# Lent weight slots, two output tiles per bank after attention, three unnormalised up tiles and four open down tiles in a two-layer encoder

### What is the reference?

```python
# layer 0: chunked band attention; layer 1: chunked gMLP; each is followed by a gated ConvFFN
def conv_ffn(h, hist, w_up, conv_w, conv_b, w_down):
    a = h @ w_up                                   # 1024 -> 2 * 2816
    full = concatenate([hist, a], axis=1)
    c = conv_b + sum(full[:, j:j + T] * conv_w[j] for j in range(3))
    gate, val = split(c, 2, axis=-1)
    return (silu(gate) * val) @ w_down             # 2816 -> 1024

for i in range(2):
    h = rms_norm(x, ln_mix[i])
    if i == 0:
        q, k, v = split(h @ w_qkv, 3)              # 16 heads of 64
        x = x + softmax(q k^T / 8 + bias, band of 9 chunks of 64) v @ w_o
    else:
        u, v = split(gelu(h @ w_in), 2)
        v = rms_norm(v, v_gain)
        x = x + (u * (w_s v + b_s)) @ w_out
    h = rms_norm(x, ln_ffn[i])
    x = x + conv_ffn(h, ...)
y = rms_norm(x, ln_final)
```

### What does the change do?

- Four raw slots are lent: w_o units 4 to 7 are loaded into memory that later holds four `b_hi` slots. The first up units take the `b_raw` slots that these four had, in the order of `RAW_ORDER`, and their splits stand earlier in the programs of ScalarE and VectorE.
- The w_o product puts its first four output tiles two to a bank; six tiles instead of five are begun ahead of the last head pair, one of them between the two transposes of that pair's first heads.
- Three instead of two pairs of up tiles use the unnormalised x. The second unit of the third pair, which was whole, is now split, in both layers. The multiplication by 1/rms is one instruction for a pair of tiles.
- Four instead of three down tiles are opened before any of them takes its third part.
- In the norm inside the gMLP, VectorE adds up the squares one split earlier in its program, and TensorE's sum over them stands one weight unit later. The sums of two norms go to other banks.

```diff
@@ -65,7 +65,7 @@
 UNITS = U_DOWN1 + DOWN_UNITS
 DOWN_PARTS = [(0, 8), (8, 16), (16, FT)]
 
-DOWN_FIRST = 3
+DOWN_FIRST = 4
 DOWN_LEAD = 4
 DOWN_ORDER = [(d, part) for d in range(DOWN_FIRST) for part in range(2)] + [(d, 2) for d in range(DOWN_FIRST)] + [
     (d, part) for d in range(DOWN_FIRST, KT) for part in range(3)]
@@ -89,8 +89,17 @@
 U_WIDE = U_GO + 2
 
 
+LENT = 4
+AT_LENT = RING_B + EXTRA
+RAW_ORDER = (1, 5, 6, 7, 8, 2, 0, 3, 4)
+
+
 def raw_slot(n):
 
+    if U_UP0 - LENT <= n < U_UP0:
+        return AT_LENT + n - U_UP0 + LENT
+    if U_UP0 <= n < U_GV:
+        return RAW_ORDER[(n - U_UP0) % RING_B]
     if n < U_WIDE:
         return slot_of(n)
     j = (n - U_WIDE) % (RING_B + EXTRA)
@@ -131,7 +140,7 @@
     for first, every in ((U_UP0, WHOLE_EVERY[0]), (U_UP1, WHOLE_EVERY[1])):
         j, g = divmod(n - first, 2)
         if 0 <= j < FT:
-            return j >= 2 and g == 1 and j % every == every - 1
+            return j >= 3 and g == 1 and j % every == every - 1
     return False
 
 
@@ -218,7 +227,9 @@
             return local.enter_context(nc.sbuf_tensor(*alloc))
 
         b_raw = [here(f"b_raw{i}", [P, 1024], F32) for i in range(RING_B - RING_A)]
-        b_hi = [here(f"b_hi{i}", [P, 1024], F32R) for i in range(RING_B - RING_A)]
+        b_hi = [here(f"b_hi{i}", [P, 1024], F32R) for i in range(RING_B - RING_A - LENT)]
+        lent = region(*((f"lent{i}", [P, 1024], F32) for i in range(LENT)))
+        b_hi += [here(f"b_hi{i}", [P, 1024], F32R) for i in range(RING_B - RING_A - LENT, RING_B - RING_A)]
         b_lo = [here(f"b_lo{i}", [P, 1024], BF16) for i in range(RING_B - RING_A)]
 
         rs = here("rs", [P, N0], F32)
@@ -241,10 +252,10 @@
         u = here("u", [P, KT, N1], F32)
         v_rs = here("v_rs", [P, 2], F32)
 
-    w_raw, w_hi, w_lo = a_raw + b_raw + extra_raw, a_hi + b_hi, a_lo + b_lo
-
-
-    raw_in = [sem(f"raw_in{i}") for i in range(RING_B + EXTRA)]
+    w_raw, w_hi, w_lo = a_raw + b_raw + extra_raw + lent, a_hi + b_hi, a_lo + b_lo
+
+
+    raw_in = [sem(f"raw_in{i}") for i in range(AT_LENT + LENT)]
     hi_made, lo_dve, lo_pool, unit_used = sem("hi_made"), sem("lo_dve"), sem("lo_pool"), sem("unit_used")
 
     def unit_source(n):
@@ -278,9 +289,9 @@
                 sp.wait_ge(unit_used, before + 1)
             else:
                 wait_lo(sp, before)
-        if n >= U_WO and RING_A <= raw_slot(n) < RING_B:
+        if n >= U_WO and (RING_A <= raw_slot(n) < RING_B or raw_slot(n) >= AT_LENT):
             sp.wait_ge(unit_used, U_WO)
-        if raw_slot(n) >= RING_B:
+        if RING_B <= raw_slot(n) < AT_LENT:
             sp.wait_ge(unit_used, U_GU + 2)
         sp.dma_start(w_raw[raw_slot(n)][:, :width], src).then_inc(raw_in[raw_slot(n)], 16)
 
@@ -665,28 +676,29 @@
                 if j == len(blocks) - 1:
                     mm.then_inc(pv_done, 1)
 
-    WO_BANKS = (4, 0, 1, 2, 3, 5, 6, 4)
-    WO_EARLY = 5
-    WO_PACE = 2
-    UP_READY = 6
+    WO_PLACES = ((4, 0), (4, 1), (0, 0), (0, 1), (1, 0), (2, 0), (3, 0), (5, 0))
+    WO_EARLY = 6
+    UP_READY = 7
 
     def wo_pe(pe, d, pairs):
 
         n = U_WO + d
         pe.wait_ge(raw_in[raw_slot(n)], 16 * loads_to(n))
         pe.wait_ge(gaps, 1)
-        pe.wait_ge(o_out, pairs[-1] + 1)
+        bank, side = WO_PLACES[d]
         for k in pairs:
-            mm = pe.matmul(psum[:, WO_BANKS[d], :N0], w_raw[raw_slot(n)][:, k * P:(k + 1) * P],
-                           o_full[:, k, :], start=k == 0, stop=k == PAIRS - 1)
+            pe.wait_ge(o_out, k + 1)
+            mm = pe.matmul(psum[:, bank, side * N0:(side + 1) * N0], w_raw[raw_slot(n)][:, k * P:(k + 1) * P],
+                           o_full[:, k, :], start=k == 0 and side == 0, stop=k == PAIRS - 1,
+                           skip_group_check=True)
         return mm
 
     def wo_rest_pe(pe):
         for d in range(KT):
-            if d == KT - 1:
-                pe.wait_ge(wo_out, 1)
             wo_pe(pe, d, range(PAIRS - 1, PAIRS) if d < WO_EARLY else range(PAIRS)).then_inc(unit_used, 1)
-            norm0.sums(pe, {4: (0, 1), 5: (2,), 6: (3, 4), 7: (5,)}.get(d, ()))
+            norm0.sums(pe, {5: (0, 1), 6: (2, 3), 7: (4, 5)}.get(d, ()))
+
+        pe.wait_ge(wo_out, 4)
 
     def attention_pe(pe):
         for r in range(3):
@@ -705,23 +717,25 @@
             turn_pe(pe, 4 * p)
             if more:
                 proj_pe(pe, p + 1, 1)
+            else:
+                wo_pe(pe, 1, range(PAIRS - 1))
             turn_pe(pe, 4 * p + 1)
             if more:
                 scores_pe(pe, 2 * p + 1)
                 proj_pe(pe, p + 1, 2)
             else:
                 pe.wait_ge(max_done, ITEMS - 1)
-                wo_pe(pe, 1, range(PAIRS - 1))
+                wo_pe(pe, 2, range(PAIRS - 1))
             weigh_pe(pe, 2 * p)
             turn_pe(pe, 4 * p + 2)
             if not more:
-                wo_pe(pe, 2, range(PAIRS - 1))
+                wo_pe(pe, 4, range(PAIRS - 1))
             turn_pe(pe, 4 * p + 3)
             if not more:
                 pe.wait_ge(max_done, ITEMS)
-                wo_pe(pe, 3, range(PAIRS - 1))
+                wo_pe(pe, 5, range(PAIRS - 1))
         weigh_pe(pe, 2 * PAIRS - 1)
-        wo_pe(pe, 4, range(PAIRS - 1))
+        wo_pe(pe, 3, range(PAIRS - 1))
 
     O_PIECES = ((0, GAP0, 0), (GAP0, NQ, GAP0 + 2))
 
@@ -779,8 +793,10 @@
             exponentials(act, 4 * p + 3)
             if more:
                 proj_high(act, p + 1, 2)
+            else:
+                splits.up_to(U_UP0 + 1)
             copy_turned(act, 4 * p + 2)
-        splits.up_to(U_UP0 + 1)
+        splits.up_to(U_UP0 + 2)
         attended(act, PAIRS - 1)
 
     def maxima(dve, m):
@@ -887,6 +903,7 @@
             self.hl, self.b, self.x_ready, self.late = hl, b, x_ready, late
 
         gather = 0
+        bank = NORM_BANK
 
         def squares(self, act, d):
             self.x_ready(act, d)
@@ -910,14 +927,14 @@
                     continue
                 if self.gather and d == self.gather:
                     pe.wait_ge(n_sum, self.at + d)
-                    pe.matmul(psum[:, NORM_BANK, :self.n], ones[:, :], gathered[:, :self.n], start=True, stop=False)
+                    pe.matmul(psum[:, self.bank, :self.n], ones[:, :], gathered[:, :self.n], start=True, stop=False)
                 pe.wait_ge(n_sq, self.at + d + 1)
-                pe.matmul(psum[:, NORM_BANK, :self.n], ones[:, :], sq[:, d % SQUARES, :self.n], start=d == 0,
+                pe.matmul(psum[:, self.bank, :self.n], ones[:, :], sq[:, d % SQUARES, :self.n], start=d == 0,
                           stop=d == KT - 1).then_inc(n_sum, 1)
 
         def sums_beside(self, pe, d):
 
-            if d >= 2:
+            if d >= 2 and self.bank == NORM_BANK:
                 self.sums(pe, [d - 2])
 
         def last_sums(self, pe):
...
@@ -1028,6 +1045,9 @@
             self.squares(act, d)
             act.activation(normed[:, d, :self.n], self.x[:, d, :], ACT.Copy, scale=gains[:, g:g + 1]).then_inc(y_gain, 1)
 
+        def last_sums(self, pe):
+            self.sums(pe)
+
         def act_after(self, act):
             self.squares(act, KT - 1)
             g = self.gain * KT + KT - 1
...
@@ -1074,14 +1094,14 @@
 
     up_low, up_sum, up_scaled, up_gap, up_tail = (
         sem("up_low"), sem("up_sum"), sem("up_scaled"), sem("up_gap"), sem("up_tail"))
-    LATE = 2
+    LATE = 3
     conv2, conv1, conv0, silu_done, prod_done = (
         sem("conv2"), sem("conv1"), sem("conv0"), sem("silu_done"), sem("prod_done"))
     act_hi, act_lo, act_bf = sem("act_hi"), sem("act_lo"), sem("act_bf")
     tails_out = sem("tails_out")
     UP = 2 * FT
     UP_BANKS = (0, 2, 4, 6)
-    DOWN_BANKS = (4, 5, 6)
+    DOWN_BANKS = (4, 5, 6, 7)
 
     own_made, own_spread = sem("own_made"), sem("own_spread")
     OWN_BESIDE = 4
@@ -1153,10 +1173,10 @@
                 self.up_pe(pe, i).then_inc(unit_used, 1)
             m = self.m
             for i, (d, part) in enumerate(DOWN_ORDER):
-                unit, bank = self.down0 + i, DOWN_BANKS[d % 3]
+                unit, bank = self.down0 + i, DOWN_BANKS[d % 4]
                 lo, hi = DOWN_PARTS[part]
-                if part == 0 and d >= 3:
-                    pe.wait_ge(down_out, KT * self.layer + d - 2)
+                if part == 0 and d >= 4:
+                    pe.wait_ge(down_out, KT * self.layer + d - 3)
                 if part == 0 and d in (0, 2):
                     free = self.at + FT - 3 + d // 2
                     pe.wait_ge(conv0, 2 * free)
@@ -1236,9 +1256,7 @@
                     dve.tensor_tensor(t[:, :k, :], t[:, :k, :], a_low[:, c % 2, :k, :n], ALU.add).then_inc(up_sum, 1)
                 if j < LATE:
                     dve.wait_ge(up_sum, c + 1)
-                    for g in range(2):
-                        mm = dve.tensor_tensor(t[:, g, :], t[:, g, :], rs[:, :n], ALU.mult)
-                    mm.then_inc(up_scaled, 1)
```

(30 more changed lines are left out.)

### What did one profiled run look like?

One profiled execution on the slowest core, in us unless ns is written; L12 is line 12 of the kernel. 1 busy time (PEld: TensorE's weight loads), 2 busy tenths in 40 slices (PEclk: granted clock), 3 DMA queues, 4 the chain that ended last, 5 costly groups with the idle time before them and its releaser, 6 DMA issues.

```text
span 592.7 us, 11754 instructions; the slowest of 8 cores (585.8 to 592.7 us)
## 1 busy us (share of the span) xinstructions
PE 567.3 (96%) x4390; PEld 490.4 (83%) x4390; DVE 445.7 (75%) x960; ACT 371.5 (63%) x789; POOL 40.0 (7%) x79
## 2 busy tenths in 40 slices
PE   5999998999999998989999999999899999999995
PEld 3565577888888887969999999799897999999895
DVE  4753236887878865489999999973787779998994
ACT  6533144656656454669778886762673868888782
POOL 0240001221212210000000000001000000000000
PEclk9999999999999999979999999899989999999999
DMA  8492332342333436495666667794959989998921
GB/s 237 135 269 55 106 108 73 106 121 86 112 98 104 121 81 209 118 326 184 257 219 214 213 216 254 227 320 150 332 177 303 338 297 300 321 305 279 316 93 39
DMA packets 35112, 115.88 MB, mean 196 GB/s; under 512 B 4688, under 2 KB 5872, under 8 KB 34928
## 3 DMA queue, kind: packets, MB, share of 16 engines
q1 hardware_dynamic: 31168, 102.46, 53.6%
q0 software_dynamic: 3696, 12.52, 7.1%
q10 hardware_dynamic: 192, 0.15, 0.1%
HBM read 113.20 MB, written 1.92 MB: 194 GB/s over the span
## 4 chain that ended last, share of the span: by engine, by line
PE 76%; DVE 10%; ACT 6%; DMA 4%; issue 3%; DVEq 0%; ACTq 0%; SPq 0%
PE psum L454 10%; PE psum L1138 9%; PE psum L1129 8%; PE psum L854 7%; PE psum L1143 5%; PE psum L456 4%; PE psum L503 4%; PE psum L504 4%; PE psum L502 4%; PE psum L858 3%; PE psum L646 3%; PE psum L663 3%; PE psum L625 3%; DVE b_lo L297 3%; PE psum L1382 3%
## 5 line engine op out<-in xcount | busy, mean ns | idle before, releaser
L297 DVE TENSOR_TENSOR a_lo<-a_raw,a_hi 128x1024 bf16<-128x1024 f32 (+2 forms) x61 | 64.3, 1068 | 51.6 <-ACT a_hi L292 51.4
L292 ACT ACTIVATE a_hi<-a_raw 128x1024 fp32r<-128x1024 f32 (+2 forms) x61 | 56.1, 937 | 41.2 <-PE psum L504 31.4
L297 DVE TENSOR_TENSOR b_lo<-b_raw,b_hi 128x1024 bf16<-128x1024 f32 (+1 forms) x57 | 66.2, 1185 | 2.7 <-ACT b_hi L292 2.7
L454 PE MATMUL psum<-gx,a_hi 128*128 128x384 f32 (+1 forms) x384 | 65.1, 321 | 0.0
L454 PEld LDWEIGHTS psum<-gx,a_hi 128*128 128x128 f32 x384 | 58.9, 189 | 4.2 <-issue 3.3
L1205 ACT ACTIVATE conv_t<-psum,taps 128x194 f32<-128x194 f32 (+1 forms) x88 | 38.1, 483 | 32.2 <-DVE psum L1256 32.2
L292 ACT ACTIVATE b_hi<-b_raw 128x1024 fp32r<-128x1024 f32 (+1 forms) x57 | 57.0, 1031 | 2.0 <-DMA b_raw<-in_w_g 1.1
L1138 PE MATMUL psum<-h_hl,b_hi 128*128 128x392 f32 (+1 forms) x296 | 56.5, 332 | 0.0
L1266 DVE SCALAR_TENSOR_TENSOR conv_t<-psum,taps,conv_t 128x194 f32<-128x194 f32 (+1 forms) x176 | 55.8, 379 | 0.0
L502 PE MATMUL psum<-a_hi,gx 128*128 128x512 f32 x90 | 52.1, 579 | 0.0
L1138 PEld LDWEIGHTS psum<-h_hl,b_hi 128*128 128x128 f32 x296 | 46.7, 188 | 0.4 <-DVE conv_t L1266 0.2
(11 more groups left out here) (213 smaller groups left out, 1191.5 us busy)
## 6 DMA issues: line engine op xcount, KB each, us to landing
b_raw<-in_w_up SPq DMA_DIRECT2D x49, 512.0 KB, 6.8
a_raw<-in_w_up SPq DMA_DIRECT2D x24, 512.0 KB, 7.0
a_raw<-in_w_kq SPq DMA_DIRECT2D x16, 512.0 KB, 3.6
b_raw<-in_w_down SPq DMA_DIRECT2D x16, 512.0 KB, 5.7
extra_raw<-in_w_up SPq DMA_DIRECT2D x15, 512.0 KB, 5.6
b_raw<-in_w_g SPq DMA_DIRECT2D x13, 512.0 KB, 8.9
a_raw<-in_w_down SPq DMA_DIRECT2D x12, 512.0 KB, 6.0
a_raw<-in_w_v SPq DMA_DIRECT2D x16, 256.0 KB, 5.6
```

Of the source, the lines that this page charges most:

```text
L292: act.activation(w_hi[s][:, :width], w_raw[r][:, :width], ACT.Copy).then_inc(hi_made, 1)
L297: engine.tensor_tensor(w_lo[s][:, :width], w_raw[r][:, :width], w_hi[s][:, :width], ALU.subtract)\
L454: pe.matmul(out, weights(n, k)[0], gx[:, part, k, cols], start=part == 0 and k == 0, stop=False)
```

### How long did it take before?

| | |
|---|---|
| time, median of 3 runs | 594.23 us (593.26 to 595.18) |
| profiled execution | 594.47 us, span of its slowest core 592.7 us |
| spans of cores 0 to 7 | 592.7, 587.1, 591.9, 586.2, 585.8, 591.3, 586.6, 591.1 us |
| granted clock of cores 0 to 7 | 0.986, 0.997, 0.993, 0.998, 0.997, 0.991, 0.998, 0.989 |
| busy on core 0 | PE 567.3 us (96%), DVE 445.7 (75%), ACT 371.5 (63%) |
| chain of waits, by engine | PE 76%, DVE 10%, ACT 6%, DMA 4%, issue 3% |

### What happened to the run time?

Run time stayed within half a per cent, up by 0.24%.

The changed kernel takes 596.09 us against 594.36 us (medians of 20 executions each): a ratio of 1.0024, with a 95% interval of 1.0015 to 1.0033. It is slower by about 1.4 us, and 7.2 us above the forecast of 588.9 us. Both medians include executions in which one die ran at a much lower clock; the ratio leaves these out.

The account below looks back on a forecast made before the run. TensorE was taken to bound the kernel, with its idle time and lower clock to be saved. Terms of 2 + 1 + 2.5 + 0.3 + 0.5 = 6.3 us, less 1, gave 588.9 us, range 585.0 to 592.8.

Parts of the forecast that it names:

- The extra split tile adds VectorE work and changes TensorE little: 0.: Up stage, third late pair: its added split was counted as VectorE work that changes TensorE little, 0 us.
- Of the 3.4 us lost to the lower clock at the start of the up stage, 2.5 us were to come back on the slow cores.: After the stalls, core 0 has 0.83 of the clock over 20 us; about 2.5 of 3.4 us return on slow cores.
- less 1 us for the slowest of eight: Whole kernel: 1 us discounted from the summed 6.3 us because the slowest of eight cores counts.
- Nothing stands between the x tiles: First up tile: first up units split before the w_o tiles end, so 2 of 2.3 us waiting return.
- 1 us of the 1.1 us for which TensorE waits for a copied transpose in the last head pair.: Last head pair: 1 us of core 0's 1.1 us wait for a copied transpose comes back.
- The fourth open down tile is worth little: Down stage: TensorE arrives with other work done but meets the same eighth-unit split; lower clock mostly stays; 0.3 us.
- The prediction's strongest objection: Down tiles: VectorE cannot follow the earlier start, stalls and clock falls return, about 594.5 us; chance of slower 0.06.
- 2.1 us for the gathered squares vanishes, VectorE's parts of x come next in line: Gathered squares: the 2.1 us wait vanishes, but VectorE's parts of x come next, so 0.5 us.
- The sum.: Whole kernel: 2 + 1 + 2.5 + 0.3 + 0.5 = 6.3 us saved, of which 1 us was discounted.

Follow-up runs that it names:

- the filled wait: Changed kernel with products that nothing reads added on TensorE ahead of its wait for the eighth down unit, 8 in layer 0, 11 in layer 1; median 610.3 us.

### Why was the prediction wrong?

**What the measured outcome comes from.** The kernel became 1.4 us slower because two parts of the change cost more than the rest brought: the third late up pair (a third pair of up tiles multiplied with the unnormalised x, which gives VectorE one more weight unit to split and one more pair to scale) and the fourth open down tile. With the lent slots, the two output tiles per bank and the earlier splits alone the kernel is faster than before, at a ratio of 0.9963 (0.9950 to 0.9976), about 2.2 us. The two parts turn this into a loss: with both undone and all else in place the ratio is 0.9958 (0.9946 to 0.9970), with both in place 1.0024 (1.0015 to 1.0033), a difference of 3.9 us. Undoing the third pair alone gives 0.9970 (0.9957 to 0.9983), 3.2 us; undoing the fourth tile alone gives 0.9984 (0.9972 to 0.9996), 2.4 us. The intervals do not tell which is the larger. Added alone to the kernel with neither they cost 1.5 and 0.7 us, 2.2 us in all against 3.9 us together. That difference of 1.7 us is an estimate with an uncertainty of about 1.4 us, from the four intervals.

**"The extra split tile adds VectorE work and changes TensorE little: 0."** This is the step that failed worst. The forecast started from "TensorE bounds the kernel" and took VectorE's added work as free. But the length of the up stage of layer 0 follows VectorE. The third pair adds a split of 1.22 us, a scaling of 0.57 us and 0.21 us on a sum, 2.0 us in all; VectorE's busy time in the stage went from 94.8 to 96.7 us, and the stage from 103.4 to 105.1 us, on each of the eight cores. On a core at full clock 1.3 us of this is TensorE waiting for VectorE's convolution, a wait that is absent with two late pairs. TensorE's granted clock shows the same from the other side. In the changed kernel one core ran this stage at a clock of 1.00 and another at 0.98 with 3.4 us at half clock in it, and both took 105.1 us. In the one profile of each kernel, the four cores that had run the stage in 103.3 to 103.5 us before were the ones that lost. The slowest core of before had taken 106.2 us, so on it the stage gave back 1.1 us, where 2.8 us were to be had.

**Of the 3.4 us lost to the lower clock at the start of the up stage, 2.5 us were to come back on the slow cores.** Four cores of before had a fall of the clock there and took 105.3 to 107.2 us in that stage; with the lent slots, the two tiles per bank and the earlier splits alone they take 103.4 us, so about 2 to 4 us were there to gain, as forecast. But the clock was not the way: seven of eight cores still fall to half the clock between 252.6 and 256.1 us, at no cost. And the four cores that had no fall before (103.3 to 103.5 us) gained almost nothing but the 0.7 us ahead of the stage, where the forecast gave the whole kernel the slow cores' gain, less 1 us for the slowest of eight.

**"Nothing stands between the x tiles", so that 2 us of the 2.3 us for which TensorE waits at the first up tile go.** Wrong, and the diff showed it: one split is placed behind the seventh w_o tile. On core 4 of the changed kernel it stands in VectorE's row ahead of the last x tile:

```profile
250.58 1.23 DVE L308 TENSOR_TENSOR b_lo<-b_raw,b_hi 128x1024 bf16<-128x1024 f32 x1 [0.86 <-ACT b_hi L303]
251.72 0.35 DVE L1625 TENSOR_TENSOR x<-x,psum 128x196 f32<-128x196 f32 x1
```

TensorE still waits 1.9 us there, on core 2 and core 4 alike. Before, it was 2.5 us on core 0, the slowest, and 1.5 us on core 4. So 0.6 us went on a slow core and not 2, and on core 4 there is 0.4 us more.

**1 us of the 1.1 us for which TensorE waits for a copied transpose in the last head pair.** That wait went, another of 1.0 us for the row maxima came; the stage went from 29.1 to 28.4 us, 0.7 us gained on every core. The mechanism was right, the size a little off.

**"The fourth open down tile is worth little", 0.3 us.** The mechanism was foreseen: TensorE arrives at the eighth down unit's split with other work done and meets the same wait. In cores without a fall its whole effect is indeed within 0.4 us (49.9 us for 49.7 in layer 0, 37.2 for 37.6 in layer 1). What was missed is that two waits of 0.39 and 0.62 us became one of 2.1 us, in layer 1 one of 2.7 us, and that behind it five of eight cores got half the clock for 3.4 us, in each layer (with three open tiles beside the third pair, none). Such a core took 51.5 us instead of 49.9, 1.6 us more. The Trainium skill (TensorE: Matmul & The Clock Gate, section "Terms") puts the penalty of time at a reduced rate at that time multiplied by the missing share; for 3.4 us at half rate this is an estimate of 1.7 us, and the traces agree with 1.6. The prediction's strongest objection named this: saved time that returns as stalls at the down tiles, each with a fall of the clock. It was right in kind.

**"2.1 us for the gathered squares vanishes, VectorE's parts of x come next in line", 0.5 us.** The waits came so: the one for the gathered squares went, and one of 1.2 to 3.1 us for the parts of x took its place. With and without the move the kernel (with two late pairs and three open down tiles) measures 0.9958 and 0.9963. That is 0.3 us in favour of the move, and the intervals separate it neither from 0 nor from the 0.5 us.

**The sum.** Even without the two harmful parts, the gain was 2.2 us and not 5.3. Terms above that did not come are one reason. Another is that a part of the gain is waited away in the gMLP. On one core of that kernel TensorE waits 4.4 us for the gathered squares, behind three waits of ScalarE of 2.19, 1.48 and 1.13 us for gMLP weights that had not landed, and five cores need 40.9 to 43.1 us from the first product of the gMLP to the mixing product, for which five cores of before took 40.5 us. How much of the gap this explains was not measured by itself.

**What stays open.** Of the 3.2 us that the third late pair costs beside the fourth down tile, the stage's length explains 1.7 us; beside three down tiles it costs 0.0026, or 1.5 us, about what the stage says. Why the two parts together cost more than each alone added up is not settled. In the gMLP the changed kernel had falls on five of eight cores and the kernel before on three; what these cost in time was not measured. Whether a core falls to half the clock is not settled by the length of the wait ahead of it. With the wait of 2.1 us, five of eight cores fell in the changed kernel, five in the kernel before with four open tiles, and one of eight in each of two profiles with two late pairs. With the two short waits, from none to three of eight fell. That the fourth tile costs 2.4 us beside the third pair is measured; that it does so through these falls is supported by the stage lengths and by the filled wait (no fall on eight cores), each from one profiled execution.

### What carries over to other kernels?

Busy shares of 97% for one engine and 92% for another, as in the up stage here, do not tell which one sets a stage's length; look for a stage that takes the same time on cores whose clocks differ, and then count work added to the other engine at full price. When an order is changed so that two short waits become one long one, the sum of idle time says nothing of what follows; look at the granted clock behind the wait on every core. When only some cores are slow, what is won on them ends at the fast cores' time, and the fast cores' own gain has to be counted by itself.

### What did the runs show of the hardware?

A fall of TensorE's clock to half for 3.4 us is free where TensorE isn't what the stage waits for: seven of eight cores of the changed kernel have one at the start of the up stage, and all eight take 105.1 us. It is not free in every kernel: in the kernel before, the four cores with a fall at that place took 105.3 to 107.2 us and the four without 103.3 to 103.5. Behind the down stage's wait of 2.1 us a fall of 3.4 us costs 1.6 us. The Trainium skill (TensorE: Matmul & The Clock Gate, section "HAM oscillation — how this bites in real kernels") describes waits inside a kernel that bring the array back to half rate; here such a fall came behind waits of 2.13 and 2.69 us, and on some cores behind none longer than 0.62 us.

One chip held cores at a granted clock of 0.81, neither full nor half, for some 140 to 160 us in most executions, of the kernel before as well. Core 0 with three open down tiles, before and in that stretch:

```profile
452.00:457.00 5.00, 5.00 (x45) 5.00 (x45) 3.96 (x8) 4.97 (x11) 0.00 (x0) 1.00 0.99 337
...
470.00:480.00 10.00, 10.00 (x95) 9.68 (x94) 8.07 (x23) 6.45 (x23) 0.00 (x0) 0.81 0.96 311
```

The up stage of layer 1, which lies in it, took 87.2 us there and 75.2 us elsewhere. The Trainium skill (TensorE: Matmul & The Clock Gate, section "Seeing it yourself") tells of a state of the whole die at 13/16 of the clock under dense matmuls on several cores; the 0.81 in the trace agrees with that figure. It does not agree with the whole die: cores fell in neighbouring pairs. In one execution with three open down tiles, cores 6 and 7 had mean clocks of 0.951 and 0.950 and took 605.2 and 603.9 us, while cores 4 and 5 of the same die had 0.997 and 0.994 and took 585.9 and 587.9 us.
